# A two-layer encoder on one core: the feed-forward input's quarters are transposed once, and the combined blocks are summed from the transposed quarters

## The chip, the cores and the metric

The kernel runs on one core of a Trainium2 chip. The metric is the device time of one execution in microseconds (us). Several executions are timed and their median is given; one more is recorded by the hardware profiler, and all rows below come from that one.

## What is computed

Two batches (256 and 512 tokens of 1024 values) go through the same two-layer encoder. A layer is attention, then a gated feed-forward block. The change lies at the start of the feed-forward block:

```
x = x + concat([o_g, o_d], axis=-1) @ w_out
h = rms_norm(x, ffn_norm, NORM_EPS)
gate, up = split(h @ w_gate_up, 2, axis=-1)
x = x + (silu(gate) * up) @ w_down
```

The 768 tokens are six tiles of 128 rows, numbered 0 to 5. All matrix products are float32, each made of three products of a high and a low part (hi·hi, hi·lo, lo·hi).

## The kernel before

`h @ w_gate_up` is made with a Strassen-Winograd scheme. The input h (768 tokens by 1024) is cut into four quarters: A11 and A12 are the left and right 512 columns of the tokens of tiles 0 to 2, A21 and A22 those of tiles 3 to 5. Seven products per weight tile replace eight. Their seven input blocks are A11, A12, A22 and four sums: S1 = A21 + A22, S2 = S1 - A11, S3 = A22 - S2 (which is A11 - A21) and S4 = A12 - S2. Products 1, 2, 5, 6, 7, 4 and 3 read A11, A12, S1, S2, S3, A22 and S4 in that order. Each block has three parts p = 0, 1, 2, of 128 tokens by 512 columns: part p of the upper quarters is in tile p, that of the lower quarters in tile p + 3. So there are 21 block parts a layer, and each must lie transposed (columns on partitions), as a high and a low part.

How a block part comes about before the change: VectorE (DVE) writes the normed row h_rows of a tile (`normed_row`, L1163). `early_rows` (L1222, L1225) makes the rows of S1 and S2 on DVE, `third_row` and `fourth_row` (L637, L643) those of S3 and S4 on GpSimd (POOL). TensorE (PE) transposes four 128x128 pieces of a block part into a PSUM bank (`transpose_block`, L1748). ScalarE (ACT) copies the bank rounded to the high part (`block_high`, L840), and DVE subtracts that from the bank for the low part (`block_low`, L1215), after which the bank is free. Three banks are used in turn.

Around it, in the same stretch, lies the end of the output product of attention. PE runs twelve output units (`output_unit`, 0 to 11, 12 matmuls of 512 columns each), and DVE adds each unit to x (`add_to_x`, L1500). Units 8 and 9 complete row tile 2, and units 10 and 11 row tile 5. When a row tile is complete, ACT squares it (`row_squares`, L813), POOL makes its inverse root (`row_rms`, L618 and L620), and DVE makes the normed row. The gate and up weights are split too: ACT makes the high part of an operand (`operand_high`, L796), DVE the low part (`operand_low`, L1204), and POOL makes sums of the raw weights of the first two tiles (`first_combinations` L652 and L655, `second_combinations` L663 and L667). The later ones DVE makes itself (L1179 and L1182, L1192 and L1196).

Then the products start: p1(0) needs the low parts of all three parts of A11, p2(0) those of A12, p5(0) those of S1, p6(0) S2, p7(0) S3, p4(0) A22, p3(0) S4. A product is 12 matmuls of 384 columns (L2029, L2031, L2033). ACT takes p1's result out of its bank (`keep_p1`, L890), and DVE adds p2's (`gate_first`, L1231).

Nothing is scheduled by a planner. Each engine runs its own list, written out by hand, strictly in order, and waits on semaphores. The order of the list is therefore the order of the work: DVE's is in the vector block (from L1595), ACT's in `ffn_norm` (L848), POOL's after the attention loop (L735), PE's after the output units (from L1994). A wait for one thing holds everything behind it on that engine. The three lines that a transposition of before rests on:

```
pe.wait_ge(block_lo.sem, block_lo.at(l, BLOCK_BEFORE[e]))
src = {A11: r1[:, 0:COLS], A12: r1[:, COLS:D], S1: s1_row(p), S2: r1[:, 0:COLS], S3: r2[:, 0:COLS],
       A22: r2[:, COLS:D], S4: r1[:, COLS:D]}[b]
```

Of the kernel before, what the change touches and what calls it, by code (L numbers as in the profile page):

```python
# [4 lines left out]
F32 = mybir.dt.float32  # L5
# [3 lines left out]
ALU = mybir.AluOpType  # L9
ACT = mybir.ActivationFunctionType  # L10
AX = mybir.AxisListType

P = 128
D = 1024
# [12 lines left out]
COLS = 512  # L27
# [151 lines left out]
for _r in range(down_operand(LAST_G, 0, 0)):  # L179
# [10 lines left out]
EVENT = {_b: _e for _e, _b in enumerate(BLOCKS)}  # L190

OUT_BANKS = 5
BLOCK_BANK = [5 + _e % 3 if _e < 15 else 6 + _e % 2 for _e in range(len(BLOCKS))]
BLOCK_BEFORE = [max([_i for _i in range(_e) if BLOCK_BANK[_i] == BLOCK_BANK[_e]], default=None) for _e in range(len(BLOCKS))]

# [23 lines left out]
def build(nc, x_prompt, x_sample, w_in, w_out, gqa_q_norm, gqa_k_norm, lam_vectors, sub_gains, gains, w_gate_up,  # L219
          w_down, ident_c, rope_c, laminit_c, y_prompt, y_sample):  # L220
    ctx = ExitStack()
    with ctx:
# [102 lines left out]
        S1_AT = [HALF_TOK, HALF_TOK + COLS, 5 * HALF_TOK]  # L325

        def s1_row(p):
            return stage_flat[:, S1_AT[p]:S1_AT[p] + COLS]

        def block_of(b):  # L330
# [64 lines left out]
        s12_done = Signal("s12_done", 6)  # L395
        s34_done = Signal("s34_done", 6)
        block_tr = Signal("block_tr", len(BLOCKS))
# [203 lines left out]
        def _(pool):  # L601
# [31 lines left out]
            def third_row(l, p):  # L633

                r1, r2 = h_rows[:, p, :], h_rows[:, p + 3, :]
                pool.wait_ge(s12_done.sem, s12_done.at(l, 2 * p + 1))
                pool.tensor_tensor(r2[:, 0:COLS], r2[:, COLS:D], r1[:, 0:COLS], ALU.subtract).then_inc(s34_done.sem, 1)  # L637

            def fourth_row(l, p):

                r1 = h_rows[:, p, :]
                pool.wait_ge(block_tr.sem, block_tr.at(l, EVENT[A12, p]))
                pool.tensor_tensor(r1[:, COLS:D], r1[:, COLS:D], r1[:, 0:COLS],  # L643
                                   ALU.subtract).then_inc(s34_done.sem, 1)
# [59 lines left out]
            for l in range(L):  # L704
# [54 lines left out]
        def _(act):  # L759
# [84 lines left out]
            def ffn_norm(l):  # L844
# [9 lines left out]
                for e in range(4, 8):  # L854
                    block_high(l, e)
# [1404 lines left out]
```

## Time and profile before

| | us |
|---|---|
| median of 3 runs | 1812.74 |
| lowest, highest | 1812.22, 1813.41 |
| the profiled execution's own time | 1814.41 |
| its span, first to last instruction | 1812.4 |
| PE busy in the span | 1760.7 (97%) |
| DVE busy | 1183.6 (65%) |
| ACT busy | 798.4 (44%) |
| POOL busy | 268.6 (15%) |

The span is what the trace shows; the profiled execution's own time is 2.0 us longer, and it is 1.7 us above the median. Granted TensorE clock over the span: 0.994 of full speed. Matmuls overlap, so a busy PE is one that always had a matmul under way. The time between the starts of two matmuls says what each costs. The same holds for DVE and ACT: the duration of one instruction is a little more than the step to the next one in a row.

### The profile page before, as it was taken

What the parts mean: (1) busy time and instruction counts of PE and PEld (TensorE: products, weight loads), DVE (VectorE), ACT (ScalarE), POOL (GpSimd) and SP (SyncE); (2) the same over time, 40 slices, a digit from 0 to 9 for tenths busy, and PEclk for the clock granted to TensorE, in tenths of its full rate; (3) what the DMA queues carried; (4) which work ended last, traced back from release to release, by engine and by line L of the source; (5) the groups of instructions that cost most, each with busy time, mean ns of one, the idle gap of its engine ahead of it and who ended that gap; (6) DMA issues with size and microseconds to landing.
All of it is one profiled execution on the core that took longest, in us unless ns stands there. A gap on an engine that the chain in (4) does not pass through costs nothing.

```text
span 1812.4 us, 28642 instructions
## 1 busy us (share of the span) xinstructions
PE 1760.7 (97%) x11280; PEld 1552.5 (86%) x11280; DVE 1183.6 (65%) x1959; ACT 798.4 (44%) x1772; POOL 268.6 (15%) x396
## 2 busy tenths in 40 slices
PE   6999999999999999999999999999899999999998
PEld 6888777778989899999888877777799898989896
DVE  5655888686756566666556468886877474756565
ACT  5233777644333333333333348775534242424242
POOL 3201435440000000000012015362400000000000
PEclk9999999999999999999999999999999999999999
DMA  5221000202222222221222110002022222222222
GB/s 173 63 66 47 25 2 25 71 1 82 71 70 70 70 69 72 60 80 47 70 70 59 59 36 25 2 25 71 31 74 70 70 71 62 69 62 68 67 81 82
DMA packets 121733, 108.20 MB, mean 60 GB/s; under 512 B 3361, under 2 KB 95649, under 8 KB 121601
## 3 DMA queue, kind: packets, MB, share of 16 engines
q1 hardware_dynamic: 120240, 101.79, 18.8%
q0 software_dynamic: 928, 3.02, 0.6%
q8 instruction: 90, 1.47, 0.3%
q10 hardware_dynamic: 432, 1.57, 0.2%
q14 instruction: 43, 0.34, 0.1%
HBM read 103.22 MB, written 3.15 MB: 59 GB/s over the span
## 4 chain that ended last, share of the span: by engine, by line
PE 69%; DVE 3%; ACT 2%; issue 1%; POOL 0%; POOLq 0%; ACTq 0%
PE bank L1707 11%; PE bank L2029 11%; PE bank L2033 11%; PE bank L2031 11%; PE bank L1709 10%; PE bank L1708 10%; PE bank L1801 2%; PE bank L1792 1%; DVE neg_max L1381 1%; PE bank L1949 1%; PE bank L1748 0%; POOL hrstd L620 0%; PE bank L1787 0%; ACT stage L974 0%; PE bank L1725 0%
## 5 line engine op out<-in xcount | busy, mean ns | idle before, releaser
L1707 PE MATMUL bank<-w_hi,hT_hi 128*128 128x512 f32 (+1 forms) x624 | 245.3, 393 | 9.9 <-DVE x L1493 9.3
L1709 PE MATMUL bank<-w_hi,hT_lo 128*128 128x512 f32 (+1 forms) x624 | 234.4, 376 | 0.0
L1708 PE MATMUL bank<-w_lo,hT_hi 128*128 128x512 f32 (+1 forms) x624 | 233.8, 375 | 0.0
L618 POOL TENSOR_TENSOR ms<-ss,eps_col 128x1 f32<-128x1 f32 x30 | 6.6, 220 | 1053.4 <-ACT headsq L813 1053.4
L1275 DVE TENSOR_TENSOR x<-x,bank 128x512 f32<-128x512 f32 x120 | 81.2, 686 | 118.8 <-PE bank L1709 118.2
L1707 PEld LDWEIGHTS bank<-w_hi,hT_hi 128*128 128x128 f32 x624 | 118.0, 189 | 43.2 <-DVE x L1493 11.5
L1709 PEld LDWEIGHTS bank<-w_hi,hT_lo 128*128 128x128 f32 x624 | 117.9, 189 | 21.9
L1708 PEld LDWEIGHTS bank<-w_lo,hT_hi 128*128 128x128 f32 x624 | 118.3, 190 | 17.0
L2029 PE MATMUL bank<-hT_hi,w_hi 128*128 128x384 f32 x368 | 123.5, 336 | 0.7 <-issue 0.7
L2033 PE MATMUL bank<-hT_hi,w_lo 128*128 128x384 f32 x368 | 123.6, 336 | 0.0
L1801 PEld LDWEIGHTS bank<-v,stage 128*128 128x128 f16 x2400 | 106.5, 99 | 19.7 <-issue 9.6
L2031 PE MATMUL bank<-hT_lo,w_hi 128*128 128x384 f32 x368 | 123.3, 335 | 0.0
L1801 PE MATMUL bank<-v,stage 128*128 128x64 bf16 (+1 forms) x2400 | 118.3, 204 | 2.9 <-DVE stage L1407 2.9
L1154 DVE TENSOR_TENSOR w_lo<-w_raw,w_hi 128x1024 fp32r<-128x1024 f32 x44 | 54.0, 1230 | 102.1 <-ACT w_hi L766 102.1
L974 ACT ACTIVATE stage<-bank,neg_max 128x512 f32<-128x512 f32 (+1 forms) x192 | 116.2, 615 | 8.4 <-DVE neg_max L1381 8.4
L796 ACT ACTIVATE w_hi<-w_raw 128x512 fp32r<-128x512 f32 x112 | 69.3, 624 | 97.3 <-DMA w_raw<-in_w_down_dram 31.1
L1707 PE MATMUL bank<-w_hi,actT_hi 128*128 128x512 f32 x264 | 104.5, 396 | 0.5 <-DVE actT_lo L1259 0.5
L1381 DVE TENSOR_REDUCE neg_max<-bank 128x2 f32<-128x1024 f32 (+1 forms) x96 | 99.8, 1039 | 7.9 <-PE bank L1709 7.0
L1709 PE MATMUL bank<-w_hi,actT_lo 128*128 128x512 f32 x264 | 104.3, 395 | 0.0
L1708 PE MATMUL bank<-w_lo,actT_hi 128*128 128x512 f32 x264 | 104.2, 395 | 0.0
L766 ACT ACTIVATE w_hi<-w_raw 128x1024 fp32r<-128x1024 f32 x44 | 46.4, 1059 | 106.3 <-PE bank L1709 106.3
L2029 PE MATMUL bank<-early_hi,w_hi 128*128 128x384 f32 x256 | 86.5, 338 | 3.5 <-issue 3.5
(214 smaller groups left out, 4601.0 us busy)
## 6 DMA issues: line engine op xcount, KB each, us to landing
x_raw<-in_w_gate_up_dram SPq DMA_DIRECT2D x44, 512.0 KB, 5.0
w_raw<-in_w_gate_up_dram SPq DMA_DIRECT2D x44, 512.0 KB, 4.0
w_raw<-in_w_in_dram SPq DMA_DIRECT2D x36, 512.0 KB, 3.7
w_raw<-in_w_down_dram SPq DMA_DIRECT2D x36, 512.0 KB, 3.8
w_raw<-in_w_out_dram SPq DMA_DIRECT2D x16, 512.0 KB, 3.7
x_raw<-in_w_down_dram SPq DMA_DIRECT2D x8, 512.0 KB, 3.7
out_dram<-stage SPq DMA_DIRECT2D x6, 512.0 KB, 2.6
gain<-in_gains_dram POOLq DMA_DIRECT2D x4, 512.0 KB, 3.9
```

The costliest lines, as they stand in the source:

```text
L796: act.activation(ring_of(r)[0], raw_of(s)[:, off:off + COLS], ACT.Copy).then_inc(ff_hi.sem, 1)
L974: act.activation(prob[:, b, h, 0:S], bank[:, 2 * b + h, 0:S], ACT.Exp, bias=neg_max[:, b, h:h + 1], accum_out=row_sum[:, t, h:h + 1]).then ...
L1154: dve.tensor_tensor(w_lo[n0 % SPLIT][:, :], w_raw[n0 % RAW][:, :], w_hi[n0 % SPLIT][:, :].bitcast(F32), ALU.subtract).then_inc(w_lo_done.s ...
L1275: dve.tensor_tensor(xs, xs, bank[:, DOWN_BANK[t], :], ALU.add).then_inc(x_added.sem, 1)
L1381: dve.tensor_reduce(neg_max[:, b, :], bank[:, 2 * b:2 * b + 2, 0:S], AX.X, ALU.max, negate=True).then_inc(max_done.sem, 1)
L1707: pe.matmul(out, a_hi, b_hi, start=first, stop=False)
L1708: pe.matmul(out, a_hi, b_lo, start=False, stop=False)
L1709: return pe.matmul(out, a_lo, b_hi, start=False, stop=last)
L1801: last = pe.matmul(out, probT[:, b, a, k, :], v[i][:, k0 // P + k, at(vcol, width)], start=(k, a, i) == terms[0], stop=(k, a, i) == terms[-1])
L2029: pe.matmul(o, b_hi[:, cols], a_hi[:, k, :], start=begin, stop=False, skip_group_check=True)
L2031: pe.matmul(o, b_hi[:, cols], a_lo[:, k, :], start=False, stop=False, skip_group_check=True)
L2033: last = pe.matmul(o, b_lo[:, cols], a_hi[:, k, :], start=False, stop=end, skip_group_check=True)
```

## The change

Only the four quarters are transposed: A11, A12, A21 and A22, 12 transpositions of a block part a layer instead of 21. The sums are made afterwards, of transposed blocks.

- ACT, at `block_high` of A11 and A12, first copies the bank in full precision into h_rows (over the row that has been transposed), then makes the high part. That is one instruction more for each of six block parts.
- DVE, in `early_sums` (in place of `early_rows`), makes S3 = A11 - A21 and S2 = A22 - S3, with the A21 and A22 operands read from their PSUM banks. The results go to h_rows.
- POOL, in `late_sums` (in place of `third_row` and `fourth_row`), makes S1 = S2 + A11 and S4 = A12 - S2 in h_rows, one right after the other.
- The high and low parts of S1 to S4 (12 block parts) are made from h_rows in SBUF instead of from a PSUM bank.
- All four engines' lists are reordered around this, as the diff shows.

```diff
-BLOCKS = [(A11, 0), (A12, 0), (A11, 1), (A12, 1), (S1, 0), (A22, 0), (S2, 0), (S3, 0), (S4, 0), (A22, 1), (S1, 1),
-          (S2, 1), (A11, 2), (A12, 2), (S3, 1), (S4, 1), (S1, 2), (A22, 2), (S2, 2), (S3, 2), (S4, 2)]
+BLOCKS = [(A11, 0), (A12, 0), (A11, 1), (A12, 1), (A22, 0), (S3, 0), (S2, 0), (S1, 0), (S4, 0), (A22, 1), (S3, 1),
+          (S2, 1), (A11, 2), (A12, 2), (S1, 1), (S4, 1), (A22, 2), (S1, 2), (S2, 2), (S3, 2), (S4, 2)]
+A21 = 7
+TRANSPOSES = [(A11, 0), (A12, 0), (A11, 1), (A12, 1), (A21, 0), (A22, 0), (A21, 1), (A22, 1), (A11, 2), (A12, 2),
+              (A21, 2), (A22, 2)]
+TR_BANK = [5 + _e % 3 for _e in range(len(TRANSPOSES))]
...
+        def row_part(b, p):
+
+            row = p + 3 if b in (S3, S2) else p
+            return h_rows[:, row, COLS:D] if b in (A12, S4, S2) else h_rows[:, row, 0:COLS]
...
+            def late_sums(l, p):
+
+                pool.wait_ge(s32_done.sem, s32_done.at(l, 2 * p + 1))
+                pool.tensor_tensor(row_part(S1, p), row_part(S2, p), row_part(A11, p), ALU.add).then_inc(s14_done.sem, 1)
+                pool.tensor_tensor(row_part(S4, p), row_part(A12, p), row_part(S2, p),
+                                   ALU.subtract).then_inc(s14_done.sem, 1)
...
                 row_rms(l, 1, 3)
-                third_row(l, 0)
                 row_rms(l, 1, 4)
-                fourth_row(l, 0)
-                third_row(l, 1)
+                late_sums(l, 0)
                 row_rms(l, 1, 2)
-                fourth_row(l, 1)
                 first_combinations(l, 0)
+                late_sums(l, 1)
                 row_rms(l, 1, 5)
                 first_combinations(l, 1)
                 second_combinations(l, 0)
-                third_row(l, 2)
-                fourth_row(l, 2)
+                late_sums(l, 2)
...
+            def block_high(l, b, p):
+                if b in (A11, A12):
+                    act.wait_ge(block_tr.sem, block_tr.at(l, TR_EVENT[b, p]))
+                    act.activation(row_part(b, p), tr_bank(b, p), ACT.Copy)
+                    src = tr_bank(b, p)
+                elif b == A22:
...
+                elif b in (S3, S2):
+                    act.wait_ge(s32_done.sem, s32_done.at(l, 2 * p + (b == S2)))
+                    src = row_part(b, p)
+                else:
+                    act.wait_ge(s14_done.sem, s14_done.at(l, 2 * p + (b == S4)))
+                    src = row_part(b, p)
+                act.activation(block_of(b)[0][:, :, p * P:(p + 1) * P], src.rearrange("p (k q) -> p k q", q=P),
                                ACT.Copy).then_inc(block_hi.sem, 1)
```

ACT's list after the change, in full order: squares 0, squares 1, A11 0, A12 0, squares 3, A11 1, A12 1, squares 4, A22 0, S3 0, S2 0, squares 2, operand 0, S1 0, S4 0, operand 1, A22 1, S3 1, S2 1, operands 2 and 3, squares 5, A11 2, A12 2, operand 4, keep_p1(0), S1 1, S4 1, operand 5, A22 2, S1 2, keep_p1(1), operands 6 and 7, S2 2, S3 2, operand 8, S4 2, operands 9 and 10.

```diff
             def block_low(l, b, p):
...
+                src = tr_bank(b, p) if b in (A11, A12, A22) else row_part(b, p)
+                dve.tensor_tensor(lo, src.rearrange("p (k q) -> p k q", q=P), hi.bitcast(F32),
                                   ALU.subtract).then_inc(block_lo.sem, 1)
...
+            def early_sums(l, p):
+
+                dve.wait_ge(block_tr.sem, block_tr.at(l, TR_EVENT[A21, p]))
+                dve.tensor_tensor(row_part(S3, p), row_part(A11, p), tr_bank(A21, p),
+                                  ALU.subtract).then_inc(s32_done.sem, 1)
+                dve.wait_ge(s32_done.sem, s32_done.at(l, 2 * p))
+                dve.wait_ge(block_hi.sem, block_hi.at(l, EVENT[A22, p]))
+                dve.tensor_tensor(row_part(S2, p), tr_bank(A22, p), row_part(S3, p),
+                                  ALU.subtract).then_inc(s32_done.sem, 1)
...
                 add_to_x(l, 6)
                 normed_row(l, 1, 3, None, None)
-                early_rows(l, 0)
                 add_to_x(l, 7)
-                block_low(l, 4)
-                block_low(l, 5)
+                early_sums(l, 0)
+                block_low(l, A22, 0)
                 add_to_x(l, 8)
                 normed_row(l, 1, 4, None, None)
-                block_low(l, 6)
-                block_low(l, 7)
-                early_rows(l, 1)
+                block_low(l, S3, 0)
+                block_low(l, S2, 0)
                 add_to_x(l, 9)
                 operand_low(l, OUT_R)
-                block_low(l, 8)
-                block_low(l, 9)
+                block_low(l, S1, 0)
+                block_low(l, S4, 0)
                 add_to_x(l, 10)
                 operand_low(l, OUT_R + 1)
                 normed_row(l, 1, 2, None, None)
-                block_low(l, 10)
-                block_low(l, 11)
+                early_sums(l, 1)
+                block_low(l, A22, 1)
+                block_low(l, S3, 1)
                 add_to_x(l, 11)
+                block_low(l, S2, 1)
                 operand_low(l, OUT_R + 2)
                 operand_low(l, OUT_R + 3)
-                block_low(l, 12)
-                block_low(l, 13)
-                block_low(l, 14)
+                block_low(l, A11, 2)
+                block_low(l, A12, 2)
                 normed_row(l, 1, 5, None, None)
                 operand_low(l, OUT_R + 4)
-                early_rows(l, 2)
-                block_low(l, 15)
+                block_low(l, S1, 1)
+                block_low(l, S4, 1)
                 gate_first(l, 0)
+                early_sums(l, 2)
                 operand_low(l, OUT_R + 5)
-                block_low(l, 16)
-                block_low(l, 17)
+                block_low(l, A22, 2)
+                block_low(l, S1, 2)
                 operand_low(l, OUT_R + 6)
                 operand_low(l, OUT_R + 7)
-                block_low(l, 18)
-                block_low(l, 19)
+                block_low(l, S2, 2)
+                block_low(l, S3, 2)
                 operand_low(l, OUT_R + 8)
-                block_low(l, 20)
+                block_low(l, S4, 2)
...
             def transpose_block(l, b, p):
...
                 if e >= 3:
-                    pe.wait_ge(block_lo.sem, block_lo.at(l, BLOCK_BEFORE[e]))
+                    bb, pp = TRANSPOSES[e - 3]
+                    if bb in (A21, A22):
+                        pe.wait_ge(s32_done.sem, s32_done.at(l, 2 * pp + (bb == A22)))
+                    if bb != A21:
+                        pe.wait_ge(block_lo.sem, block_lo.at(l, EVENT[bb, pp]))
...
                 output_unit(7)
-                transpose_block(l, 4)
-                transpose_block(l, 5)
+                transpose_block(l, A21, 0)
+                transpose_block(l, A22, 0)
                 output_unit(8)
-                transpose_block(l, 6)
-                transpose_block(l, 7)
                 output_unit(9)
-                transpose_block(l, 8)
-                transpose_block(l, 9)
+                transpose_block(l, A21, 1)
+                transpose_block(l, A22, 1)
                 output_unit(10)
-                transpose_block(l, 10)
-                transpose_block(l, 11)
                 output_unit(11)
-                transpose_block(l, 12)
-                transpose_block(l, 13)
-                transpose_block(l, 14)
+                transpose_block(l, A11, 2)
+                transpose_block(l, A12, 2)
...
                 p1(0)
-                transpose_block(l, 15)
                 p2(0)
+                transpose_block(l, A21, 2)
+                transpose_block(l, A22, 2)
                 p1(1)
-                transpose_block(l, 16)
-                transpose_block(l, 17)
                 p2(1)
-                transpose_block(l, 18)
-                transpose_block(l, 19)
                 p5(0)
-                transpose_block(l, 20)
                 p6(0)
```

## Rows read from the trace of the kernel before

**Rows 1.** The page: span; busy us, share and instructions of each engine.
```profile
span 1812.4 us, 28642 instructions
...
PE 1760.7 (97%) x11280; PEld 1552.5 (86%) x11280; DVE 1183.6 (65%) x1959; ACT 798.4 (44%) x1772; POOL 268.6 (15%) x396
```

**Rows 2.** Windows, layer 1: length; busy us of PE, PEld, DVE, ACT, POOL; clock.
```profile
1287.00:1297.00 10.00, 7.15 (x42) 5.93 (x41) 10.00 (x12) 4.61 (x9) 5.55 (x5) 1.00 0.00 0
1297.00:1307.00 10.00, 9.19 (x58) 8.62 (x57) 9.85 (x14) 4.96 (x9) 6.84 (x5) 1.00 0.15 54
```

**Rows 3.** Timeline of PE, both layers: start, length, idle time before and its releaser.
```profile
398.49 0.41 PE L2029 MATMUL bank<-early_hi,w_hi 128*128 128x384 f32 x1 [1.73 <-issue]
...
1262.54 1.03 PE L1748 MATMUL bank<-ident,h_rows 128*128 128x128 f32 x8
...
1285.04 0.63 PE L1748 MATMUL bank<-ident,h_rows 128*128 128x128 f32 x4 [0.78 <-DVE hT_lo L1215]
...
1289.53 1.92 PE L1748 MATMUL bank<-ident,h_rows 128*128 128x128 f32 x12 [1.09 <-DVE h_rows L1163]
1293.17 0.42 PE L2029 MATMUL bank<-early_hi,w_hi 128*128 128x384 f32 x1 [1.73 <-issue]
...
1307.21 0.63 PE L1748 MATMUL bank<-ident,h_rows 128*128 128x128 f32 x4 [1.02 <-DVE hT_lo L1215]
```

**Rows 4.** L1748 by source (min/median/max ns), then a chain piece: eight of them.
```profile
L1748 PE MATMUL bank<-ident,h_rows x144: 270/273/329, 367.9 to 1307.6; 128*128 128x128 f32 x144
...
L1748 PE MATMUL bank<-ident,stage x24: 270/272/330, 378.0 to 1300.3; 128*128 128x128 f32 x24
...
1262.70 0.87 PE bank L1748 x8
```

**Rows 5.** Timeline of DVE, layer 1: start, length, op.
```profile
1277.46 1.27 DVE L1163 SCALAR_TENSOR_TENSOR h_rows<-x,rstd,gain 128x1024 f32<-128x1024 f32 x1
1278.66 1.28 DVE L1215 TENSOR_TENSOR hT_lo<-bank,hT_hi 128x512 fp32r<-128x512 f32 x2
...
1283.60 0.69 DVE L1204 TENSOR_TENSOR w_lo<-x_raw,w_hi 128x512 fp32r<-128x512 f32 x1 [1.74 <-ACT w_hi L796]
1284.21 1.28 DVE L1215 TENSOR_TENSOR hT_lo<-bank,hT_hi 128x512 fp32r<-128x512 f32 x2
...
1286.01 1.23 DVE L1204 TENSOR_TENSOR w_lo<-x_raw,w_hi 128x512 fp32r<-128x512 f32 x1
1287.15 2.32 DVE L1163 SCALAR_TENSOR_TENSOR h_rows<-x,rstd,gain 128x1024 f32<-128x1024 f32 x1
...
1292.39 1.27 DVE L1215 TENSOR_TENSOR early_lo<-bank,early_hi 128x512 fp32r<-128x512 f32 x2
```

**Rows 6.** Timeline of POOL, layer 1.
```profile
1283.91 1.52 POOL L643 TENSOR_TENSOR h_rows<-h_rows 128x512 f32<-128x512 f32 x1
1285.40 1.28 POOL L652 TENSOR_TENSOR x_raw<-x_raw 128x512 f32<-128x512 f32 x1
1286.76 1.63 POOL L655 TENSOR_TENSOR x_raw<-x_raw 128x512 f32<-128x512 f32 x1
```

**Rows 7.** Timeline of ACT, layer 1.
```profile
1263.17 1.09 ACT L840 ACTIVATE early_hi<-bank 128x512 fp32r<-128x512 f32 x2 [1.35 <-PE bank L1748]
...
1281.89 1.06 ACT L813 ACTIVATE headsq<-x 128x1024 bf16<-128x1024 f32 x1 [3.76 <-DVE x L1500]
...
1282.95 0.62 ACT L796 ACTIVATE w_hi<-x_raw 128x512 fp32r<-128x512 f32 x1
```

**Rows 8.** Windows of PE alone: length, busy us (count), granted clock, DMA.
```profile
342.30:344.50 2.20, 0.04 (x1) 1.00 0.00 0
344.50:345.90 1.40, 1.40 (x6) 1.00 0.00 0
345.90:349.70 3.80, 3.80 (x29) 0.55 0.61 203
...
1290.00:1293.10 3.10, 1.41 (x10) 1.00 0.00 0
```

More of the change, by code:

```diff
@@ L847, in ffn_norm @@
                 row_squares(l, 1, 1)
[L848 to L849 removed]
+                block_high(l, A11, 0)
+                block_high(l, A12, 0)
                 row_squares(l, 1, 3)
[L851 to L852 removed]
+                block_high(l, A11, 1)
+                block_high(l, A12, 1)
                 row_squares(l, 1, 4)
[L854 to L855 removed]
+                block_high(l, A22, 0)
+                block_high(l, S3, 0)
+                block_high(l, S2, 0)
                 row_squares(l, 1, 2)
                 operand_high(l, OUT_R)
[L858 to L859 removed]
+                block_high(l, S1, 0)
+                block_high(l, S4, 0)
                 operand_high(l, OUT_R + 1)
[L861 to L862 removed]
+                block_high(l, A22, 1)
+                block_high(l, S3, 1)
+                block_high(l, S2, 1)
                 operand_high(l, OUT_R + 2)
                 operand_high(l, OUT_R + 3)
[L865 to L866 removed]
                 row_squares(l, 1, 5)
[L868 removed]
+                block_high(l, A11, 2)
+                block_high(l, A12, 2)
                 operand_high(l, OUT_R + 4)
                 keep_p1(l, 0)
[L871 removed]
+                block_high(l, S1, 1)
+                block_high(l, S4, 1)
                 operand_high(l, OUT_R + 5)
[L873 to L874 removed]
+                block_high(l, A22, 2)
+                block_high(l, S1, 2)
                 keep_p1(l, 1)
@@ L877, in ffn_norm @@
                 operand_high(l, OUT_R + 7)
[L878 to L879 removed]
+                block_high(l, S2, 2)
+                block_high(l, S3, 2)
                 operand_high(l, OUT_R + 8)
[L881 removed]
+                block_high(l, S4, 2)
                 operand_high(l, OUT_R + 9)
@@ L1727, in transpose_rows, with transpose_block @@
                     last.then_inc(h_tr.sem, 1)
-            def transpose_block(l, e):
-                b, p = BLOCKS[e]
-                if b in (A11, A12, A22):
-                    pe.wait_ge(h_ready.sem, h_ready.at(l, T + POS[p + 3 if b == A22 else p]))
-                elif b in (S1, S2):
-                    pe.wait_ge(s12_done.sem, s12_done.at(l, 2 * p + (b == S2)))
-                else:
-                    pe.wait_ge(s34_done.sem, s34_done.at(l, 2 * p + (b == S4)))
-                if e >= 3:
-                    pe.wait_ge(block_lo.sem, block_lo.at(l, BLOCK_BEFORE[e]))
+            def transpose_block(l, b, p):
+                e = TR_EVENT[b, p]
+                row = p + 3 if b in (A21, A22) else p
+                pe.wait_ge(h_ready.sem, h_ready.at(l, T + POS[row]))
+                if e >= 3:
+                    bb, pp = TRANSPOSES[e - 3]
[3 more added lines that the diff above has]
+                        pe.wait_ge(block_lo.sem, block_lo.at(l, EVENT[bb, pp]))
                 elif e == 2:
@@ L1743, in transpose_block @@
                     pe.wait_ge(mix_diff.sem, mix_diff.at(l, 4 * T - 1))
-                r1, r2 = h_rows[:, p, :], h_rows[:, p + 3 if p < 3 else p, :]
-                src = {A11: r1[:, 0:COLS], A12: r1[:, COLS:D], S1: s1_row(p), S2: r1[:, 0:COLS], S3: r2[:, 0:COLS],
-                       A22: r2[:, COLS:D], S4: r1[:, COLS:D]}[b]
+                src = h_rows[:, row, COLS:D] if b in (A12, A22) else h_rows[:, row, 0:COLS]
                 for k in range(4):
-                    last = pe.transpose(bank[:, BLOCK_BANK[e], k * P:(k + 1) * P], src[:, k * P:(k + 1) * P],
-                                        ident[:, :])
+                    last = pe.transpose(bank[:, TR_BANK[e], k * P:(k + 1) * P], src[:, k * P:(k + 1) * P], ident[:, :])
                 last.then_inc(block_tr.sem, 1)
```

78 lines of the change are left out of this document (20 added, 58 removed).

## The prediction

> **What bounds the kernel now.** I read the page first: PE is busy 97% of a span of 1812.4 us, DVE 65% [rows 1]. On the whole this kernel is bound by TensorE, and fewer transpositions should pay. But the change touches one stretch of each layer, so the windows of that stretch come next. There the order is reversed: from 1287 to 1297 PE is busy 7.15 of 10 us and DVE all 10.00, from 1297 to 1307 DVE 9.85 [rows 2]. PE's timeline names its waits in layer 1: 0.78 and 1.02 us for a low part that frees a bank, 1.09 for the normed row of tile 2, 1.73 ahead of p1(0), which waits for the low part of A11's last part [rows 3]. The wait ahead of p1(0) in layer 0 is the same, 1.73, 894.68 us earlier [rows 3], so I work in layer 1's times and count everything twice. All four waits end with DVE.
>
> How DVE's time goes is in its own timeline. A pass over 512 columns takes 0.68 but steps by 0.60 in a row (two take 1.28), a normed row steps by 1.20 (1277.46 to 1278.66) [rows 5]. Some take longer: the low part L1204 at 1286.01 takes 1.23, the normed row at 1287.15 2.32 [rows 5]. POOL's L652 runs then, 1285.40 to 1286.68, and L655 to 1288.39 [rows 6]. L1204 ends 0.56 after the first, the row 1.08 after the second; L655 itself took 1.63 instead of 1.28 because L1204 ended only at 1287.24. So an operation of DVE and one of POOL exclude each other, in turns. The two L1215 at 1284.21 lie under POOL's L643 (1283.91, 1.52) and take their usual 1.28 [rows 5, 6]: they read one operand from PSUM. L1204 and the normed row read both from SBUF.
>
> **What is removed.** 36 of 84 transpositions a layer go, 72 of 168 in all (144 + 24 [rows 4]). Eight in a row are 0.87 of the chain [rows 4], 0.109 each: 72 x 0.109 = 7.8 us, 3.9 a layer. That is the whole gain if PE were the bound throughout. The two bank waits (0.78, 1.02) may go with their transpositions.
>
> **What is added and moved.** ACT gets six copies a layer. A copy steps by about 0.50 (two take 1.09 [rows 7]), 3 us a layer; ACT is busy 4.61 of 10 [rows 2], and the copies delay A11's and A12's low parts by under 1 us, hidden while output units run. DVE's count stays: 21 low parts and 6 sums. POOL's stays at 6 passes of 1.28 [rows 6]. Three things differ. The sums on DVE now read a bank, so they never wait for POOL. Twelve low parts (S1 to S4) now read two SBUF operands, as L1204 does. And DVE's work for p = 1 (two sums, A22, S3, S2), mostly done before or in DVE's idle time until now, stands between the normed row of tile 2 and A11's last low part.
>
> I walk the queues with these steps: DVE 0.60, row 1.20, POOL 1.26, ACT 0.50, squares 1.06 [rows 5 to 7]; a result reaches another engine 0.03 to 0.1 after its end (ACT's high part ends 1283.57, DVE starts 1283.60; the row ends 1289.47, PE starts 1289.53 [rows 3, 5, 7]), 0.2 after PE (ACT starts 0.63 after four transpositions begin [rows 3, 7]). Start: the first transpositions at 1262.54, unchanged [rows 3].
>
> Up to unit 8 all is as before within 0.1: tile 3's row comes at 1272.7, A21 and A22 of p = 0 after it. DVE makes S3 and S2 until 1275.8. POOL makes S1 and S4 from 1275.9 to 1278.4. The row of tile 4 wants SBUF at 1277.3, inside S4, and is done at 1279.6. PE waits 0.4 for it. Low parts of S3 and S2 follow, then unit 9's addition at 1280.75, squares of tile 2 at 1281.5, operand 0's high part, and its low part on DVE at 1283.17 (before: 1283.60 [rows 5]). PE makes units 10 and 11 without a break and is done at 1286.1.
>
> From 1283.17 DVE has no gap. Its list is: operand 0, S1, S4, unit 10, operand 1, row 2 (5 x 0.60 + 1.17); sums S3 and S2 (1.32, one waits for the other), A22, S3, unit 11, S2, operands 2 and 3 (6 x 0.60). That brings A11's last low part to 1292.3. POOL's passes add 1.2 (S4's low part behind L652), 0.6 (operand 1 behind L655), 0.8 (S3's behind POOL's S1) and 0.6 (S2's behind POOL's S4): 1295.5. p1(0) starts at 1296.3, against 1293.17 [rows 3]: 3.1 late. The same list before had three DVE passes fewer (1.9) and 1.65 of waits for POOL; the rest is the earlier start of 0.43. PE stands still for 3.2 us before the transpositions of A11 and A12 (row 2 is done at 1289.25, before 1289.47) and for nearly 6 after them.
>
> From there: A12's low part 1296.4, row 5 behind L655 (done 1299.3), operand 4, S1 and S4 of p = 1 (one behind L663, 1.2) until 1302.2, gate_first, S3 and S2 until 1304.0, operand 5, A22. POOL makes the last S1 until 1305.8 and S4 until 1307.1; S1's low part waits for that and ends at 1307.7. p5(0) starts at 1307.85; PE came at 1305.5. Five more passes on DVE bring S2's low part, and p6(0) starts at 1311.15. Before it started after the last wait and 0.44 of transposition, 1307.21 + 0.4 = 1307.6 [rows 3]. **That is 3.55 late per layer.** Behind it DVE has gaps again, and no wait of PE is seen.
>
> **The clock.** A still PE has a price of its own. Before, PE was idle 342.3 to 344.5, and from 345.9 to 349.7 the granted clock was 0.55 while it was busy, nearly all of it at 1.2 GHz instead of 2.4; with 1.41 busy of 3.1 us it stayed at 1.00 [rows 8]. The new stretch has PE idle for some 9 of 10 us, so I take the fall, with 3.8 us at half rate from p1(0) on. p1(0) and p2(0) end 1.9 later. ACT takes p1 out 1.9 later and DVE's S1 low part follows it; some of that was waiting for POOL anyway. Walked through, p5(0) comes at 1309.35, p6(0) at 1312.65: 5.05 late. The bounds for this are 0 and the whole 1.9.
>
> The profiled execution took 1814.4. 1814.4 + 2 x 5.05 = 1824.5. Its own time is 1.7 above the median of the runs, so I forecast 1822.8.
>
> One rule bears on the price of the twelve low parts. L1215, their row so far, never waits; L1204, like them in operands, does [rows 5, 6]. With no wait for the twelve, p1(0) would come at 1294.3 and p6(0) near 1307.4. The Trainium skill, page "SBUF — State Buffer", section "Who interferes with whom", says that a DVE instruction with two SBUF inputs contends with a GpSimd instruction that reads SBUF. By it the forecast holds; by L1215's rows the result would be a draw.
>
> **The rivals.** (a) *The clock stays up.* For it: it stayed up around 1290 [rows 8]. Against: here the idle time is twice as long. 1812.7 + 2 x 3.55 = 1819.8. (b) *The twelve low parts don't wait for POOL.* Then the longer DVE list and the saved transpositions cancel, p6(0) is at 1307.4: 1812.3. (c) *Faster: DVE isn't held by POOL at all*, because POOL's passes fall into gaps of DVE. Its place is the list from 1283.17. Without any waits p1(0) starts at 1292.3 and p6(0) at 1304.1, 3.5 early: 1805.7. It decides once over half of the some 7 us of waits in a layer are gone. The full 7.8 would give 1804.9. Against it: DVE had those waits in the trace of before, with less exposed work. That the change doesn't do what it says I leave out: the sums are the same, and the lists show 12 transpositions of a block.
>
> **How the numbers follow.** Forecast 0.50, (a) 0.22, (b) 0.13, (c) 0.15. The difference that a measurement can tell is 0.2%, 3.6 us. Slower is the forecast and (a), 0.72; (b) is the same, 0.13; faster 0.15. The forecast's own range is 1817 to 1828: 2 x 0 to 2 x 1.9 for the clock, and 0.7 us a layer for the turns between POOL and DVE, of which one turn is 1.26. To hold 8 in 10 it goes down to 1810, which takes in (b), and up to 1829.
>
> **What would show it.** Right: L1748 with 96 transpositions; L1215 of S parts at 1.2 to 1.9 us next to POOL's passes; PE idle over 3 us ahead of A11's last transpositions and over 4 ahead of p1(0), in both layers; DVE without a gap from about 1283 to 1308; a clock near 0.5 in the first products. Wrong: p1(0) earlier than 1293.2, or low parts of S at 0.68 beside a running POOL pass, or another stretch of the kernel that changes length.

## The result, and the profile after

| us | before | after |
|---|---|---|
| median (6 runs each) | 1812.84 | 1820.95 |
| lowest, highest | 1812.22, 1813.41 | 1819.79, 1821.46 |
| the profiled execution's own time | 1814.41 | 1821.28 |
| its span | 1812.4 | 1819.3 |

The changed kernel is slower: ratio 1.0042, 95% interval 1.0031 to 1.0052. That is 8.1 us on the medians and 6.9 on the two profiled executions. Beside [rows 1], the page of after has its span, and the busy time and instructions of each engine:

```profile
span 1819.3 us, 28504 instructions
...
PE 1757.2 (97%) x11208; PEld 1550.2 (85%) x11208; DVE 1187.1 (65%) x1959; ACT 804.3 (44%) x1784; POOL 268.9 (15%) x396
```

The change did what it says. PE has 72 matmuls fewer, ACT has 12 copies more, DVE and POOL have the same counts. PE's busy time fell by 3.5 us only, although the 72 transpositions took 7.8 by the prediction's count: matmuls at a lower clock, seen below, give part of it back. No busy total grew by as much as the 6.9 us by which the span did. The time must be in waits, and the timeline of PE in layer 1 shows them (start, length, idle time before and its releaser; it answers to [rows 3]):

```profile
1264.98 1.03 PE L1760 MATMUL bank<-ident,h_rows 128*128 128x128 f32 x8
...
1282.10 1.09 PE L1760 MATMUL bank<-ident,h_rows 128*128 128x128 f32 x8 [0.31 <-DVE h_rows L1174]
...
1291.51 1.32 PE L1760 MATMUL bank<-ident,h_rows 128*128 128x128 f32 x8 [2.78 <-DVE h_rows L1174]
1298.26 0.66 PE L2035 MATMUL bank<-early_hi,w_hi 128*128 128x384 f32 x1 [5.43 <-issue]
...
1305.14 1.04 PE L1760 MATMUL bank<-ident,h_rows 128*128 128x128 f32 x8
1311.33 0.41 PE L2035 MATMUL bank<-early_hi,x_hi 128*128 128x384 f32 x1 [0.98 <-issue]
1314.54 0.44 PE L2035 MATMUL bank<-hT_hi,x_hi 128*128 128x384 f32 x1 [0.87 <-DVE hT_lo L1228]
```

These are, in order: the first transpositions; A21 and A22 of p = 1, waiting for the row of tile 4; A11 and A12 of p = 2, waiting for the row of tile 2; p1(0); A21 and A22 of p = 2; p5(0); p6(0). Before, there were four waits of 0.78, 1.09, 1.73 and 1.02 [rows 3]. Now there are five, of 10.37 us together, two of them 2.78 and 5.43.

Times of two executions are best compared from a common event, since the layers ahead shift them. From the first transpositions (1262.54 before, 1264.98 after), in us:

| layer 1, from the first transpositions | before | predicted | after |
|---|---|---|---|
| row 4's transpositions start | | 17.11 | 17.12 |
| A11's and A12's last transpositions start | 26.99 | 26.8 | 26.53 |
| p1(0) starts | 30.63 | 33.76 | 33.28 |
| p5(0) starts | 41.32 | 46.81 | 46.35 |
| p6(0) starts | 45.05 | 50.11 | 49.56 |

So p6(0) is 4.51 late in layer 1 and 4.53 in layer 0, 9.0 together, and the two profiled executions differ by 6.9. The span between the first transpositions of the two layers grew by 2.92 only (894.67 to 897.59), the rest of layer 1 by 4.46. So 1.6 of the 9.0 comes back in layer 0 behind p6(0). PE of before has two waits there, 0.68 and 0.48, that PE of after doesn't have. Another 0.5 lies ahead of the first transpositions of layer 0 (367.87 before, 367.39 after), where nothing was changed.

The list of DVE in that stretch (timeline of DVE, start, length; beside [rows 5]):

```profile
1285.59 0.69 DVE L1215 TENSOR_TENSOR w_lo<-x_raw,w_hi 128x512 fp32r<-128x512 f32 x1 [1.74 <-ACT w_hi L795]
...
1286.80 1.79 DVE L1228 TENSOR_TENSOR hT_lo<-h_rows,hT_hi 128x512 fp32r<-128x512 f32 x1
...
1289.11 1.15 DVE L1215 TENSOR_TENSOR w_lo<-x_raw,w_hi 128x512 fp32r<-128x512 f32 x1
1290.18 1.27 DVE L1174 SCALAR_TENSOR_TENSOR h_rows<-x,rstd,gain 128x1024 f32<-128x1024 f32 x1
...
1293.30 1.38 DVE L1228 TENSOR_TENSOR hT_lo<-h_rows,hT_hi 128x512 fp32r<-128x512 f32 x1
...
1295.20 1.16 DVE L1228 TENSOR_TENSOR hT_lo<-h_rows,hT_hi 128x512 fp32r<-128x512 f32 x1
...
1297.48 0.68 DVE L1228 TENSOR_TENSOR early_lo<-bank,early_hi 128x512 fp32r<-128x512 f32 x1
...
1300.23 1.77 DVE L1215 TENSOR_TENSOR x_lo<-x_raw,x_hi 128x512 fp32r<-128x512 f32 x1
1303.52 1.76 DVE L1228 TENSOR_TENSOR early_lo<-h_rows,early_hi 128x512 fp32r<-128x512 f32 x1 [1.51 <-ACT early_hi L850]
...
1310.12 1.10 DVE L1228 TENSOR_TENSOR early_lo<-h_rows,early_hi 128x512 fp32r<-128x512 f32 x1 [1.25 <-ACT early_hi L850]
```

From 1285.59 to the row at 1297.48 there is no gap. That row is A11's last low part, for which p1(0) waits. Between them stand four passes that took 1.79, 1.15, 1.38 and 1.16 in place of 0.68: S4 of p = 0, operand 1, S3 and S2 of p = 1. They are the four that the prediction named. The last three rows are operand 4 and the low parts of S1 of p = 1 and p = 2. In all, five of the twelve low parts of S1 to S4 in layer 1 took longer than 0.7 (1.10 to 1.79). POOL ran beside them (timeline of POOL; the weight sums of [rows 6], then a late sum):

```profile
1286.42 1.61 POOL L654 TENSOR_TENSOR x_raw<-x_raw 128x512 f32<-128x512 f32 x1 [0.49 <-DVE w_lo L1215]
1288.12 1.60 POOL L657 TENSOR_TENSOR x_raw<-x_raw 128x512 f32<-128x512 f32 x1
...
1292.86 1.27 POOL L644 TENSOR_TENSOR h_rows<-h_rows 128x512 f32<-128x512 f32 x1 [3.15 <-DVE h_rows L1238]
```

L644 ends at 1294.13; the S3 low part that started at 1293.30 ends 0.55 later.

Windows of PE (length, busy us and count, granted clock, DMA), beside [rows 8]:

```profile
1291.00:1293.00 2.00, 1.28 (x8) 1.00 0.00 0
1293.00:1298.20 5.20, 0.00 (x0) 0.57 0.00 0
1298.20:1304.00 5.80, 5.74 (x18) 0.50 0.01 3
1304.00:1310.00 6.00, 6.00 (x39) 1.00 0.00 0
```

The clock is at 1.2 GHz when p1(0) comes and stays there for 5.8 us of work.

### The profile page after: what moved, and what is told of

Its sections match the earlier page's. It is cut to its first block, busy times and chain, and to the rows that moved or that the text cites. A ratio compares the mean times of both kernels' runs of the same rounds, so it can differ in the third digit from the quotient of the medians.

```text
span 1819.3 us, 28504 instructions
## 1 busy us (share of the span) xinstructions
PE 1757.2 (97%) x11208; PEld 1550.2 (85%) x11208; DVE 1187.1 (65%) x1959; ACT 804.3 (44%) x1784; POOL 268.9 (15%) x396
## 4 chain that ended last, share of the span: by engine, by line
PE 87%; DVE 6%; ACT 3%; issue 2%; POOL 1%; DMA 0%; ACTq 0%; POOLq 0%; DVEq 0%
PE bank L1721 15%; PE bank L1723 14%; PE bank L1722 14%; PE bank L2035 11%; PE bank L2039 11%; PE bank L2037 11%; PE bank L1812 4%; PE bank L1803 3%; DVE neg_max L1395 1%; PE bank L1960 1%; POOL hrstd L628 1%; PE bank L1798 1%; ACT stage L985 1%; PE bank L1739 1%; DVE h_rows L1174 1%
```

## The experiments

The theory is the prediction's: DVE's list sets p1(0) and p6(0), because twelve low parts can now be held up in turns with POOL; the clock adds a part. "After the first transpositions" is always counted in layer 1.

### Are transpositions worth anything by themselves?

The kernel before, where a transposition of S1 to S4 is cut to its first piece:

```diff
-                for k in range(4):
+                for k in range(1 if b in (S1, S2, S3, S4) else 4):
```

> The kernel before, with one of the four transpositions of each sum block left in and three left out: 36 fewer a layer, as many as the change saves, and nothing else touched (three quarters of each sum block then hold an older block's values, so this is not the layer's result). My theory (in this stretch DVE and the turns between DVE and POOL set the pace, PE does not): DVE has hardly a gap from unit 8 to p6(0), so only the waits around unit 9 and the last bank wait shrink; some 1 us a layer, about 2 in all: near 1811. The rival, PE is the bound and each transposition counts: 7.8 less, 1805.

Measured: 1811.38 against 1812.9, ratio 0.999 (0.998 to 0.9999). Timeline of PE:

```profile
1280.84 0.30 PE L1748 MATMUL bank<-ident,h_rows 128*128 128x128 f32 x1 [2.05 <-DVE hT_lo L1215]
1285.32 1.59 PE L1748 MATMUL bank<-ident,h_rows 128*128 128x128 f32 x9 [1.39 <-DVE h_rows L1163]
1288.96 0.42 PE L2029 MATMUL bank<-early_hi,w_hi 128*128 128x384 f32 x1 [2.05 <-DVE early_lo L1215]
```

The first transpositions are at 1258.33, so p1(0) starts 30.63 us after them, to the hundredth where it was before [rows 3]. The waits have grown from 0.78, 1.09 and 1.73 to 2.05, 1.39 and 2.05 and have taken up what was saved. The last transposition starts 44.67 us after the first ones in both layers, as before, and again waits for a low part (0.89 in layer 1). This is so although the clock was 0.56 in the 3.6 us behind p1(0) of layer 1, where it had been 1.00 before. The gain comes behind that point. The first product of tile 2, p1(2), starts 57.39 after the first transpositions in layer 0 against 58.60 before, where the wait of 0.68 is gone, and 57.44 against 57.69 in layer 1. 7.8 us less of TensorE's work is worth 1.5 us here.

### What do DVE's turns with POOL cost?

**Away with them on DVE's side.** In the changed kernel, ten of the twelve low parts read an idle PSUM bank in place of h_rows, as the quarters' low parts do:

```diff
                 src = tr_bank(b, p) if b in (A11, A12, A22) else row_part(b, p)
+                if b in (S1, S2, S3, S4):
+                    src = (bank[:, 2, :] if (b, p) in EARLY_LOWS else src if (b, p) in ((S3, 2), (S4, 2)) else
+                           bank[:, 4, :])
```

> The changed kernel, but the low parts of ten of the twelve sum blocks read an idle PSUM bank instead of h_rows as one operand (all but the last S3 and S4; the low parts are then not those of the sums). The list of DVE and POOL is the same; only those ten passes no longer read two SBUF operands. My theory: they stop waiting for POOL, p1(0) starts 2 us earlier and p6(0) 3 to 3.7 earlier in each layer: 1814. The rival, what costs is the longer list of DVE passes alone: 1821, no change.

Measured: 1815.38, ratio 1.0013 (1.0004 to 1.0022), 5.6 us under the changed kernel. p1(0) comes 31.93 after the first transpositions (33.28), p6(0) 46.94 (49.56). The timeline of DVE and POOL shows S4's low part of p = 0 beside POOL's first weight sum:

```profile
1282.19 1.30 POOL L655 TENSOR_TENSOR x_raw<-x_raw 128x512 f32<-128x512 f32 x1 [0.50 <-DVE w_lo L1216]
1282.56 0.68 DVE L1232 TENSOR_TENSOR hT_lo<-bank,hT_hi 128x512 fp32r<-128x512 f32 x1
...
1283.76 1.65 DVE L1216 TENSOR_TENSOR w_lo<-x_raw,w_hi 128x512 fp32r<-128x512 f32 x1
...
1291.90 0.69 DVE L1232 TENSOR_TENSOR early_lo<-bank,early_hi 128x512 fp32r<-128x512 f32 x1 [0.24 <-ACT early_hi L851]
```

The same instruction in the same place takes 0.68 instead of 1.79, and POOL's 1.30 instead of 1.61. Without the turns of S4, S3 and S2 the list is 2.3 us shorter ahead of p1(0) (1.11, 0.70 and 0.48), and p1(0) gained 1.35, not the 2 that were expected. The rows show what took some 0.9 back. Operand 1 (the third row) still reads two SBUF operands; it now meets POOL's next weight sum earlier in its course and takes 1.65 instead of 1.15. Operands 2 and 3 lose another 0.15 (1.43 for the two instead of 1.28). The last row is A11's last low part: it now waits 0.24 for ACT.

**Away with them on POOL's side.** In the changed kernel POOL makes no weight sums (four of its statements, six instructions a layer, become a semaphore increment; one is shown):

```diff
-                pool.tensor_tensor(gate[:, 0:COLS], up[:, 0:COLS], gate[:, 0:COLS],
-                                   ALU.subtract).then_inc(t_done.sem, 1)
+                pool.sem_inc(t_done.sem, 1)
```

> The changed kernel without POOL's six sums of raw weights a layer (first_combinations of tiles 0 and 1, second_combinations of tile 0; the products then read unsummed weights, so this is not the layer's result); the semaphores are raised all the same. DVE's list is untouched. My theory: DVE's passes that sat behind them (S4's low part 1.1, operand 1's 0.5 ahead of p1(0); operand 4's 1.1 and S1's 1.1 behind it) fall to 0.68; p1(0) about 1.3 earlier, p6(0) 2.5: 1816. The rival, only the length of DVE's list counts: no change, 1821.

Measured: 1815.04, ratio 1.0012 (1.0003 to 1.0021), 5.9 us under the changed kernel; p1(0) 31.72 after the first transpositions, p6(0) 46.81. Timeline of DVE, the low parts of S4 (p = 0), S3 and S2 (p = 1):

```profile
1282.40 0.69 DVE L1224 TENSOR_TENSOR hT_lo<-h_rows,hT_hi 128x512 fp32r<-128x512 f32 x1
...
1287.31 1.38 DVE L1224 TENSOR_TENSOR hT_lo<-h_rows,hT_hi 128x512 fp32r<-128x512 f32 x1
...
1289.22 1.16 DVE L1224 TENSOR_TENSOR hT_lo<-h_rows,hT_hi 128x512 fp32r<-128x512 f32 x1
```

The first has lost its wait with the weight sum. The other two, beside the two late sums, which stayed, take what they took after: 1.38 and 1.16. This is rival (b) tried from both ends: the turns are real. 5.6 us of the 8.1 hang on the ten low parts and 5.9 on the six weight sums. The two overlap (S4 of p = 0 and S1 of p = 1 are in both), and neither run is free of turns. Neither parts the turns from the clock either: with p1(0) earlier, the clock was 0.68 and 0.69 on average in the first 5.4 us from p1(0) on, where after the change it was 0.50 for 5.8.

### Is it the order of DVE's list?

In the changed kernel the sums of p = 1 and the low part of A22 move up into the idle time ahead of operand 0 (the 1.74 above):

```diff
                 add_to_x(l, 9)
+                early_sums(l, 1)
+                block_low(l, A22, 1)
                 operand_low(l, OUT_R)
...
                 normed_row(l, 1, 2, None, None)
-                early_sums(l, 1)
-                block_low(l, A22, 1)
```

ACT's high part of A22 moves ahead of the squares of tile 2.

> The changed kernel with DVE's two sums of p = 1 and the low part of A22 moved ahead of operand 0's low part, where DVE stood idle for some 2.4 us, and A22's high part of p = 1 ahead of the squares of tile 2 on ACT. If the length of DVE's list were all, p1(0) would start 1.9 us earlier and the total fall by near 4: 1817. By the turns with POOL the gain is much smaller: POOL's two sums then follow its weight sums directly and hold the normed row of tile 2 (1.2 later), and ACT's squares and copy set the start of A11's last low part: p1(0) 0.2 to 0.5 earlier in each layer, 1820.

Measured: 1820.97, ratio 1.0042 (1.0028 to 1.0056), the changed kernel's time. Three passes, 1.9 us, left the list, and p1(0) came 0.45 earlier. Timeline of DVE, the row of tile 2:

```profile
1290.80 2.28 DVE L1174 SCALAR_TENSOR_TENSOR h_rows<-x,rstd,gain 128x1024 f32<-128x1024 f32 x1
```

and of POOL:

```profile
1290.29 1.71 POOL L644 TENSOR_TENSOR h_rows<-h_rows 128x512 f32<-128x512 f32 x1
```

The row took 1.27 and now takes 2.28. POOL's late sums moved up too, met the row in place of the low parts, and the turns were taken there. PE waited 3.86 for that row where it had waited 2.78.

### What does the clock cost?

PE is kept at work with matmuls of 256 columns on stale data, whose result nobody reads (`filler(n)` issues n of them). In the first kernel 40 of them follow A12's last transposition:

```diff
...
+                pe.wait_ge(x_added.sem, x_added.at(l, out_added(10)))
+                filler(0)
                 transpose_block(l, A11, 2)
                 transpose_block(l, A12, 2)
+                filler(40)
```

> The changed kernel with 40 matmuls of 256 columns more in each layer, written over a bank that the next product clears, right behind the transpositions of A12's last part: PE has work in the gap ahead of p1(0). My theory: the granted clock then stays at 2.4 GHz, p1(0) starts at the same time as in the changed kernel (5.4 us gap, the filler takes 4.6), steps by 0.17 instead of 0.32, and p6(0) comes about 1.5 us earlier in each layer: near 1818. The rival, the slow clock is covered by DVE anyway: 1821, no change. Should the clock stay low all the same, p1(0) would start late and the time go up by some microseconds.

Measured: 1819.61, ratio 1.0039 (1.0024 to 1.0054). Windows of PE:

```profile
1286.90:1289.60 2.70, 0.00 (x0) 1.00 0.01 3
1290.00:1292.00 2.00, 1.99 (x13) 0.66 0.00 0
1292.00:1294.00 2.00, 2.00 (x12) 0.50 0.00 0
1294.00:1296.00 2.00, 2.00 (x18) 0.98 0.00 0
```

A gap of 2.8 us, ahead of the transpositions, was enough. During it the clock was at 1.00, and it fell behind it, while PE worked. The fillers ran at half rate and held p1(0) back by 0.7 (33.99). So this run doesn't price the clock, and the next one has 20 fillers ahead of the transpositions as well.

> As filler_in_the_gap, with 20 matmuls of 256 columns more between output unit 11 and the transpositions of A11's last part, where PE stood still for 2.8 us: with the filler in the second gap alone the clock had already fallen at the first. My theory: now the clock stays at 2.4 GHz through both, p1(0) starts as in the changed kernel (33.3 us after the first transposition), steps by 0.17, and the next sums on DVE, which wait for p1 to be taken out and for p2, come 0.9 earlier, p6(0) too: 1.8 less in all than the changed kernel, 1819. The rival, DVE and POOL cover the slow clock wholly: no change from 1821. If the idle time and its clock were the main cost: 5 us per layer less, near the kernel before.

Measured: 1818.78, ratio 1.0032 (1.002 to 1.0044), 2.2 us under the changed kernel. Windows of PE, from before the gaps to behind p2(0), and at p5(0):

```profile
1288.00:1298.00 10.00, 8.91 (x71) 1.00 0.00 1
1298.00:1304.00 6.00, 5.88 (x37) 1.00 0.01 3
...
1309.60:1310.60 1.00, 1.00 (x6) 1.00 0.29 82
1310.60:1314.00 3.40, 3.40 (x12) 0.52 0.35 130
```

p1(0) comes at 33.37, as in the changed kernel, and p5(0) at 44.83 instead of 46.35: 1.5 earlier. The wait ahead of p5(0) grew to 2.00 in exchange, and behind it the clock fell after all. p6(0) is 1.5 earlier (48.03). It then runs partly at the lower clock itself, and p5(1), which follows, is 0.9 earlier (50.84 against 51.75). So 2.2 us are left of 2 x 1.5 in the end. The two intervals overlap, but four of the five executions lie below the fastest of the changed kernel.

### Would a part of the change pay?

The kernel before makes only the sums of p = 0 in the new way, early, when DVE has room. Its seven transpositions of a block part become four (A11, A12, A21, A22), 18 a layer in place of 21; the low parts of S1 and S4 (p = 0) are put behind those of A11 and A12, and the low part of S2 (p = 2) goes ahead of two weight operands. DVE also adds unit 9 to x ahead of the low parts of S3 and S2 (p = 0), so the list differs in its order too.

```diff
+NEW = (0,)
...
+                summed = p in NEW and b in (S1, S2, S3, S4)
+                src = row_part(b, p) if summed else tr_bank(b, p)
...
                 output_unit(7)
-                transpose_block(l, 4)
-                transpose_block(l, 5)
+                transpose_block(l, A21, 0)
+                transpose_block(l, A22, 0)
                 output_unit(8)
-                transpose_block(l, 6)
-                transpose_block(l, 7)
                 output_unit(9)
-                transpose_block(l, 8)
-                transpose_block(l, 9)
+                transpose_block(l, A22, 1)
```

> A mix: only the sums of p = 0 are made of transposed blocks (A21's part 0 transposed; ACT's two copies, DVE's two sums from PSUM, POOL's two sums, low parts from SBUF); p = 1 and p = 2 are summed in rows and transposed as before. 24 fewer transpositions in all, those that lie ahead of unit 10, where PE was still never idle. S1's and S4's low parts of p = 0 are put off until A11's last low part is out, and S2's last low part goes ahead of two weight operands. My theory: where PE is the bound, transpositions do count: unit 9 ends 0.7 earlier, tile 2's normed row 1 to 1.9 earlier, p1(0) some 1.5 and p6(0) 1 to 2 earlier than before in each layer: 1809 to 1811. The rival, turns with POOL take it back: 1813 or more.

Measured: 1811.77 against 1812.79, ratio 0.9991 (0.9982 to 1.0). A second time, below, 1812.27 against 1812.71. In both layers the last transposition starts 43.20 after the first ones, against 44.67 before: 1.5 earlier, 3 in the two. By the medians 1.0 us came the first time and 0.4 the second. The next run takes from this only the move of S2's low part, in the kernel before:

```diff
                 block_low(l, 17)
+                block_low(l, 18)
                 operand_low(l, OUT_R + 6)
                 operand_low(l, OUT_R + 7)
-                block_low(l, 18)
```

> The kernel before with one thing moved: the high and low part of S2's last part ahead of weight operands 6 and 7 (and the two raw sums behind the first). It sets how much of the mix's gain is only that order. My theory: p6(0) waited for a bank that this low part frees; it starts up to 1.2 us earlier in each layer, the operands are needed only later: 1810.5 to 1812. The rival, p6(0) is bound by PE there: no change, 1812.9.

Measured: 1812.82 against 1812.79, ratio 1.0 (0.9991 to 1.0008). Timeline of PE, the last transposition and the start of the next weight tile:

```profile
1305.40 0.60 PE L1748 MATMUL bank<-ident,h_rows 128*128 128x128 f32 x4
...
1315.01 0.41 PE L2029 MATMUL bank<-hT_hi,w_hi 128*128 128x384 f32 x1 [0.64 <-issue]
```

and of ACT:

```profile
1313.39 0.64 ACT L796 ACTIVATE w_hi<-x_raw 128x512 fp32r<-128x512 f32 x1 [2.32 <-DMA x_raw<-in_w_gate_up_dram]
...
1314.44 0.47 ACT L902 ACTIVATE stage<-bank 128x384 f32<-128x384 f32 x1
```

The wait of 1.02 ahead of the last transposition [rows 3] is gone, but that transposition starts 44.96 after the first ones, 0.29 later than before. In this execution the clock had fallen behind the wait of 1.73 ahead of p1(0), in both layers, and from p1(0) to the next transposition 3.51 passed instead of 2.17. So the profile doesn't show what the move is worth by itself; the medians show that it is nothing that can be told.

The second PE row is p4(0), a product of tile 0. Its operands are ready; it waits 0.64 until ACT has taken p7(0) out of its bank (L902). That stands in ACT's list behind the first high part of tile 2's weights (L796), whose transfer hadn't landed. The kernel with one part by the new way has the same wait, 0.90 in layer 1 and 1.51 in layer 0. The kernel before waits in layer 0 only, 0.68 ahead of p3(0). With one part by the new way, layer 1, ACT gets the transfer 51.45 after the first transpositions (51.28 before), and PE is there 1.3 earlier than before. So of the 1.5 gained up to the last transposition 0.35 are left at p1(2) in layer 1 (57.34 against 57.69) and 0.65 in layer 0 (57.95 against 58.60): 1.0 together.

In both of these kernels the clock had fallen behind the wait ahead of p1(0). So the last runs put fillers in the gaps (7 and 16 matmuls of 256 columns with one part by the new way, 7 and 12 in the kernel before), with the kernel without filler once more beside them:

> The kernel with one part by the new way, and in each layer 7 matmuls of 256 columns on stale data (result never read) ahead of the transpositions of A11's and A12's last parts and 16 more behind them, in the two gaps of PE (1.10 and 2.38 us). In the profile of that kernel the clock was 0.55 for 3.6 us from p1(0) on, and its 12 matmuls took 3.5 us instead of 2.0; PE never waits again until the next weight tiles. Theory (the clock takes back part of what the hybrid saves): clock 1.00 in that stretch, p6(0) about 1.5 us earlier per layer, of which the wait for the next weight tiles (0.90) takes up to half: 1809 to 1810.5. Rival (the fall is hidden like most of it after the change, or everything is given back to the weight transfers): 1811.8 again.

> The kernel before with the same 7 matmuls in its first gap (1.09 us) and 12 in its second (1.73 us), on stale data, result never read. In its one profiled execution the clock stayed at 1.00 there; in the kernel with one low part ahead the same 1.73 us wait was followed by 0.59. If the clock falls in few executions of the kernel before: 1812.8, no change. If it falls in most of them and the profiled one was an exception: 1810.5 to 1811.5. If the fillers get in the way of the transpositions: up to 0.5 us later per layer, 1813.8.

> The kernel with one part by the new way once more, beside its version with filler and on the same chip: 1811.8 again, within 0.5 us, and a clock near 0.55 behind the wait ahead of p1(0) if that is fixed by the length of the wait (2.38 us); 1.00 if it is a matter of luck at this length.

| | median | ratio (95%) | clock from p1(0) | p1(0), last transposition |
|---|---|---|---|---|
| one part, filler | 1811.22 | 0.9992 (0.9983 to 1.0001) | 1.00 | 28.83, 43.22 |
| one part, again | 1812.27 | 0.9998 (0.9989 to 1.0007) | 0.58 | 28.81, 43.20 |
| before, filler | 1811.98 | 0.9996 (0.9987 to 1.0005) | 1.00 | 30.64, 44.69 |

The two last columns are us after the first transpositions. With the filler the clock stays up, and the last transposition comes at the same moment. Timeline of PE:

```profile
1289.17 0.41 PE L2075 MATMUL bank<-early_hi,w_hi 128*128 128x384 f32 x1 [0.48 <-issue]
1291.34 0.60 PE L1789 MATMUL bank<-ident,h_rows 128*128 128x128 f32 x4
...
1298.02 0.63 PE L1789 MATMUL bank<-ident,h_rows 128*128 128x128 f32 x4 [1.46 <-DVE hT_lo L1243]
```

p1(0) and its followers are through earlier, and then PE waits 1.46 for a low part. There the clock's fall cost nothing in this stretch: DVE covered all of it. None of the three intervals is clear of 1. The 1.05 us between the two versions of one part is not settled: their intervals overlap, and two measurements of the same kernel differ by 0.5 (1811.77, 1812.27). Nor do these runs tell how often the clock falls in the kernel before: 1811.98 lies between the two cases that were expected. No version that makes the layer's result is faster than the kernel before by what can be told.

## Why the prediction was right

**Bound and removal.** That PE, 97% busy, is not the bound in this stretch was right. fewer_transposes shows it without the rest of the change: 7.8 us of work gone, 1.5 us gained, and the last transposition no earlier.

**The walk.** Up to the row of tile 4 it was exact (17.11 against 17.12). The sum overstated the turns ahead of p1(0). They were put at 1.2, 0.6, 0.8 and 0.6, 3.2 us together. By the rows above, each less 0.68, they were 1.11, 0.47, 0.70 and 0.48, or 2.76. That is 0.44 of the 0.48 by which p1(0) came earlier than forecast. From p1(0) to p6(0) 16.35 were forecast and 16.28 measured, and that close a fit is partly luck: a turn was forecast for the row of tile 5, which took 1.28 and had none, and operand 4 behind it had one (1.77). So p6(0) is 4.5 late and not 5.05: the sum would have given 1821.7 in place of 1822.8, against 1820.95 measured. The remaining 0.8 is what is left of two further errors that go opposite ways. Of the 9.0 us 2.1 came back outside the stretch, which the prediction held for nothing. And it took 1.7 off for the distance of the profiled execution from the median, while the changed kernel's lies only 0.33 above its own.

**The range and the signs.** The ends 1817 and 1828 don't follow from the terms given for them: 1819.8 less 1.4 is 1818.4, and 1819.8 with 3.8 and 1.4 is 1825.0. Of the signs, two didn't come as written. PE's wait ahead of A11's last transpositions was 2.78 and not over 3. DVE had gaps between 1285.59 and p6(0), of 0.27, 1.51 and 1.25, all of them waits for ACT. And one sign of being wrong did come in part: behind p6(0) of layer 0 the kernel got 1.6 shorter.

**The clock.** The fall was right, in both layers. Its length was too short: 3.8 us at half rate were taken, 5.8 came. p1(0) alone takes 3.98 instead of 2.17, so ACT takes it out 1.8 later, and that is the path that the prediction gave (1.9); what the fall adds behind p1(0) meets a PE that waits 0.98 ahead of p5(0) anyway. The price on p6(0) was put at 1.5 (5.05 less 3.55). By filler_in_both_gaps p6(0) is 1.53 earlier without the fall, though 2.2 us in all are left of that. And in one part by the new way a fall of 3.6 us cost nothing up to the last transposition: what a fall costs depends on what DVE has ready, and not on its length alone.

**The rule cited.** Low parts that now read two SBUF operands take turns with POOL where it runs beside them, 1.10 to 1.79 against 0.68 (five of the twelve in layer 1), and the ten that read a bank take 0.68 or 0.69 throughout. So the trace agrees with the Trainium skill, page "SBUF — State Buffer", section "Who interferes with whom".

**The rivals.** (a), the clock stays up, 1819.8: it did not, and where it was kept up as far as p5(0) the time was 1818.8. (b), no waits for POOL, 1812.3: the waits came, and where they were taken out of ten of the twelve the time was 1815.4, not 1812.3. There p1(0) came at 31.93, near the 31.76 of (b); p6(0) came at 46.94 and not at 44.9. Between the two the clock was low (0.68 on average in the first 5.4 us from p1(0) on, behind a wait of 4.72) and DVE waited for ACT. That the rest is mostly the clock is likely, but no run took both away. (c), 1805.7, would need all turns gone, which no run did; the two that took away part of them are at 1815.0 and 1815.4.

**What was missed.** The expectations for one part by the new way and for the low part ahead were both too low. Each counted a wait of PE as time to be had and didn't ask what comes late next. With one part by the new way that was the raw weights of tile 2, through ACT's list; with the low part ahead the profiled execution lost its gain to the clock. One part with filler was put too low as well (1809 to 1810.5 expected, 1811.22 measured).

## What to carry to other kernels

The busiest engine of the page can be idle exactly where a change takes work from it; ask the windows of that stretch first, and price the change by the engine whose list has no gap there. When a source moves from PSUM to SBUF, count for each DVE pass whether POOL runs beside it. Before counting a wait as gain, find the next thing that is late: here, of 1.5 us saved in each layer up to the last transposition, 0.35 and 0.65 were left two products behind a weight transfer.

## What the hardware showed beyond that

The clock can fall behind a gap, when PE is busy again. In filler_in_the_gap, after 2.8 us without a matmul, PE worked again from 1289.61, and the clock was 0.66 from 1290 and 0.50 from 1292, with PE fully busy. In filler_in_both_gaps, after 2.00 us without, it was 1.00 for the first microsecond of p5(0) and 0.52 for the next 3.4. It isn't always so: in sums_in_the_idle_time PE stood still from 1289.3 to 1293.1, and the clock was 1.00 up to 1291, 0.67 in the next microsecond and 0.50 in the one after that.

The length of the gap doesn't decide alone. Ahead of p1(0) of layer 0 the kernel before waits 1.73, and before_with_one_low_part_ahead waits 1.73 as well; all instructions up to there are the same in both. Windows of PE from p1(0) on, of the kernel before:

```profile
398.40:402.10 3.70, 3.61 (x22) 1.00 0.02 4
```

and of before_with_one_low_part_ahead:

```profile
396.90:400.60 3.70, 3.59 (x12) 0.56 0.02 4
```

So behind a gap of this length the same instructions can bring a fall or none, and two profiles can differ by 1.5 us from p1(0) to the next transposition (2.17 and 3.70) in a stretch that no edit has touched. What decides it no run here shows.
